# Turning a tile's exponentials before making the scores two tiles ahead, in prompt attention

## The edit

In a step of the loop, the scores of tile it + 2 are made after the turning of tile it's exponentials and no longer before it. The first two tiles' scores still come ahead of the loop, and the lists of the other engines are as they were.

```diff
             logits(0)
             logits(1)
             for it, (i, h) in enumerate(ATT):
-                if it + 2 < len(ATT):
-                    logits(it + 2)
                 pe.wait_ge(p_ready, it + 1)
                 for q0 in pt_keys(it):
                     b = 2 + (q0 // 4)
@@ -776,6 +774,8 @@
                     for j in range(q0, min(q0 + 4, i + 1)):
                         ins = pe.transpose(slot[b][:, (j - q0) * P:(j - q0 + 1) * P], pr[:, it % 2, j * P:(j + 1) * P], ident)
                     full(ins, ("PT", it, q0))
+                if it + 2 < len(ATT):
+                    logits(it + 2)
                 if it % 2 == 0:
                     if it >= 4:
                         turn_out(it // 2 - 2)
```

## What the kernel has to compute

```python
def _fox_block(q, cq, q_pos, k, v, ck, k_pos):
    s = jnp.einsum('bqhd,bkhd->bhqk', q, k).astype(jnp.float32) * (HEAD_DIM ** -0.5)
    s = s + jnp.transpose(cq, (0, 2, 1))[..., :, None] - jnp.transpose(ck, (0, 2, 1))[..., None, :]
    causal = k_pos[None, :] <= q_pos[:, None]
    s = jnp.where(causal, s, -jnp.inf)
    p = jax.nn.softmax(s, axis=-1)
    return jnp.einsum('bhqk,bkhd->bqhd', p.astype(v.dtype), v)
```

## Baseline

| what | value |
|---|---|
| median of 3 runs | 1964.19 us (1959.7 to 1966.42) |
| the profiled execution | 1968.34 us, its span 1966.5 us |
| granted TensorE clock, mean | 0.927 |
| busy over the span: PE, DVE, ACT, POOL | 89%, 41%, 23%, 12% |
| first and last scores of the attention (L745) begin | 513.9 us and 695.7 us |
| 619 to 642 us: PE, DVE, ACT busy of 23 us | 22.08, 11.42, 14.88 us |
| 550 to 573 us: PE busy of 23 us | 0.29 us, granted clock 0.60 |
| 642 to 665 us: PE busy of 23 us | 22.42 us, granted clock 1.00 |
| longest wait of POOL for forget sums (L2137) | 59.9 us, until 583.46 us |

### Its profile

The page is one execution under the profiler, slowest core; times in us unless marked ns, Lnnn a source line. Parts: engine busy times, 40 slices in busy tenths (PEclk is TensorE's granted clock), DMA queues, the critical chain, the costliest instruction groups (busy, mean ns, idle before and its releaser), DMA issues.

```text
span 1966.5 us, 25284 instructions
## 1 busy us (share of the span) xinstructions
PE 1758.3 (89%) x8880; PEld 924.5 (47%) x8880; DVE 798.9 (41%) x2439; ACT 446.4 (23%) x852; POOL 236.8 (12%) x191
## 2 busy tenths in 40 slices
PE   3899789999929987898888899999999999999985
PEld 1466554544516655564653344444434444444442
DVE  4894810014315443223372243443434444443338
ACT  1223122101416631303331111111111111111122
POOL 0000010000100004000000112222222222222210
PEclk8898679999969988899779899999999999999988
DMA  7851240001120047300154599999999999999666
GB/s 275 360 220 20 76 155 0 1 0 65 51 66 22 23 143 274 133 0 1 54 182 113 200 392 361 376 379 379 379 374 375 375 376 345 362 379 380 178 188 250
DMA packets 109752, 407.17 MB, mean 207 GB/s; under 512 B 27703, under 2 KB 38619, under 8 KB 79916
## 3 DMA queue, kind: packets, MB, share of 16 engines
q1 hardware_dynamic: 90620, 336.36, 44.5%
q0 software_dynamic: 19008, 69.21, 13.3%
HBM read 340.30 MB, written 63.78 MB: 205 GB/s over the span
## 4 chain that ended last, share of the span: by engine, by line
PE 49%; issue 6%; DVE 2%; ACT 2%; DMA 1%; POOL 0%; SPq 0%; POOLq 0%; DVEq 0%; ACTq 0%
PE psum L1030 23%; PE psum L1041 11%; PE psum L882 6%; PE psum L1009 3%; PE psum L1048 1%; PE psum L925 1%; PE psum L918 1%; PE psum L908 1%; PE psum L960 1%; DVE arena L1781 1%; ACT arena L1999 1%; DMA arena<-h_rows,arena 0%; DVE arena L1767 0%; DVE arena L1769 0%; DMA arena<-moe_rows 0%
## 5 line engine op out<-in xcount | busy, mean ns | idle before, releaser
L1030 PE MATMUL psum<-arena 128*32 128x512 f32 (+2 forms) x2016 | 463.8, 596 | 1.1 <-ACT arena L2046 1.1
L1030 PEld LDWEIGHTS psum<-arena 128*32 128x32 f32 (+2 forms) x2016 | 169.0, 139 | 241.7 <-issue 239.8
L1041 PE MATMUL psum<-arena,tail 128*32 128x512 f32 (+2 forms) x1000 | 231.6, 595 | 0.0
L1713 DVE TENSOR_TENSOR arena<-arena,psum 128x256 f32<-128x256 f32 x65 | 39.6, 609 | 339.3 <-ACT arena L2051 336.2
L2202 POOL DMA_INDIRECT moe_rows<-arena x64 | 101.3, 1583 | 576.6 <-DVE arena L1741 357.6
L1041 PEld LDWEIGHTS psum<-arena,tail 128*32 128x32 f32 (+2 forms) x1000 | 79.9, 138 | 105.3 <-issue 105.3
L882 PE MATMUL psum<-arena 128*128 128x512 f32 (+1 forms) x288 | 125.6, 598 | 0.5 <-ACT arena L1977 0.5
L2051 ACT ACTIVATE arena<-psum 128x256 f32<-128x256 f32 x65 | 24.9, 383 | 444.4 <-PE psum L1030 444.4
L714 PE MATMUL psum<-arena 128*128 128x512 f32 (+1 forms) x384 | 125.8, 491 | 0.0
L745 PE MATMUL psum<-arena 128*128 128x512 f32 (+2 forms) x192 | 76.6, 509 | 36.4 <-DVEq L1435 36.0
L882 PEld LDWEIGHTS psum<-arena 128*128 128x128 f32 (+1 forms) x288 | 69.1, 241 | 55.6 <-issue 40.4
(11 more groups left out here) (490 smaller groups left out, 2136.0 us busy)
## 6 DMA issues: line engine op xcount, KB each, us to landing
arena<-in_w_exp_gate SPq DMA_DIRECT2D x66, 1024.0 KB, 19.8
arena<-in_w_exp_up SPq DMA_DIRECT2D x66, 1024.0 KB, 25.6
arena<-in_w_exp_down SPq DMA_DIRECT2D x66, 1024.0 KB, 22.5
arena<-in_w_ada SPq DMA_DIRECT2D x12, 2048.0 KB, 9.5
arena<-in_w_ada_final SPq DMA_DIRECT2D x4, 2048.0 KB, 7.9
arena<-in_cache_k SPq DMA_DIRECT2D x32, 256.0 KB, 4.2
arena<-in_cache_v SPq DMA_DIRECT2D x32, 256.0 KB, 3.8
arena<-moe_rows SPq DMA_DIRECT2D x16, 512.0 KB, 11.3
```

The source lines that it names most:

```text
L1030: ins = pe.matmul(slot[2 + par][lo:hi, :].rearrange("p (u n) -> p u n", u=2), xTs[:, par, k, lo:hi], gu, start=(k == 0), stop=(k == KD - 1))
L1041: ins = pe.matmul(slot[1][lo:hi, n * 512:(n + 1) * 512], hTs[:, k, lo:hi], down_ring[at][:, k * D + n * 512:k * D + (n + 1) * 512], start= ...
```

## Measured

Run time stayed within half a per cent, up by 0.23%.

The median went from 1963.64 us (1957.55 to 1967.93, 18 runs) to 1967.55 us (1962.91 to 1974.69, 18 runs). The ratio of the new kernel to the old is 1.0023, 95% interval 1.0012 to 1.0034: slower by 4.5 us (2.4 to 6.7 us), a small loss, but one clear of the noise.

A forecast was written before the change was run, and what follows sets the result against it. The prediction took TensorE to bound the prompt's attention, so only its waits count: -3.3 us removed and +2.4 added over six heads, plus 0.5 us at each end, about zero. It said 1964 us, 80% between 1959.5 and 1970.5.

The forecast's parts named there:

- prediction of no change: Whole kernel: within 0.3% of the old time, chance 0.80; faster by over 0.3% 0.07, slower by over 0.3% 0.13.
- the 36 us gap: TensorE's 36.0 us wait for the third head's forget sums; said to swallow what the first two heads win or lose.
- only the old waits and new ones could count: TensorE in attention: matmuls stay the same in number and shape, so only waits matter, in six heads behind the gap.
- The new wait of 0.4 us ahead of the 1024-key tile's turning: Longest tile: 3.2 us from scores to freed bank against 2.8 us of TensorE work; 0.4 us a head, +2.4 us.
- No wait for the shorter tiles: Tiles under 1024 keys: the chain shrinks as the work does, so no wait was expected.
- The waits to be removed: TensorE's waits before turning exponentials (2.9 us) and outputs (1.5 us) go: about 0.55 us a head, -3.3 us over six.
- The ends: Restart behind the gap, turning before scoring, loses some 0.5 us; the last head, with less cover, another 0.5 us.
- The sum: Six heads: -3.3 + 2.4 = -0.9 us; with the losses at restart and last head, about zero.
- The stated way to the slower side: Shorter tiles also wait for exponentials, some 1.5 us a head, 9 us, 1973 us; slower by over 0.3% had 0.13.

## Afterwards

### Why the prediction of no change was wrong

**The main cause.** The measured loss of 4.5 us (2.4 to 6.7) comes mainly from the weighing, which now waits for VectorE's division: 10.1 us in the attention where no such wait of a matmul stood before. The scores of the tile one ahead are made one turning later; VectorE passes over them later; the division, which frees the bank the weighing fills, stands behind that pass. A head, from one turning of its 1024-key tile to the next, grew from 18.86 to 19.61 us, by 0.75 us. With the swap made only at the 768-key tile of each head, the weighing waited 1.00 us, and 0.47 of the 0.75 us a head were there. With the division put ahead of the pass in the new order, all of these waits went, the head fell to 19.05 us, and the whole kernel came to 0.9999 of the old one's time (0.9985 to 1.0013). In the old order the same move of the division changed nothing (18.85 us a head).

The 0.19 us a head that stayed go with longer waits for ScalarE's copies, 1.14 us a head against 0.58 in the old kernel; that these are the whole of it, no run shows. From VectorE's first pass behind the 36 us gap to the last output's turning, the new order with the division moved still took 2.6 us more than the old kernel's 118.28 us, which is the upper edge of what that interval allows: 0.8 us in four heads, 1.1 in the restart with its first head and 0.7 in the last head.

**The step that failed.** The prediction counted what lay between the longest tile's scores and its turning, and took the exponentials and copies as the only chain that hangs on those scores. It left out the other chain: scores, VectorE's pass, division, output bank, weighing. TensorE needs the end of that chain sooner. In the new kernel it comes to the weighing after one turning, one short scoring and the output's turning, some 1.1 us behind the scores (640.76 to 641.86), while the division ends 2.0 us behind them (642.80). The trace of the kernel before told of it: the weighing already began 0.17 us behind the division's end. The prediction said that only the old waits and new ones could count, and that holds; but it looked for new ones at one place alone, ahead of the turnings.

**The new wait of 0.4 us ahead of the 1024-key tile's turning.** The prediction's one term of loss, 2.4 us over six heads, did not show in the new kernel, because the weighing's wait of 0.99 us stands before it and hid it. With the division moved ahead of the pass it came, 0.88 us: the mechanism was right, and the size was less than half of what came. The estimate set 2.8 us of TensorE's work against 3.2 us of chain; measured in that kernel, the work from the scores' end to the end of the weighing was 2.6 us (636.93 to 639.49), and the turning began 3.4 us behind the scores (640.37).

**No wait for the shorter tiles.** Nearly right for the turnings: 0.15 us a head ahead of the 512-key tile's, 0.26 with the division moved.

**The waits to be removed.** The waits of 0.34 us ahead of a turning of exponentials and 0.24 us ahead of an output's both went, 0.58 us a head where 0.55 was said. It was also right that the 36 us gap swallows what the first two heads win or lose: VectorE's first pass behind it began at 585.92 us before and 584.25 us after, set by the arrival of the forget sums.

**The ends.** The prediction put 0.5 us on the restart behind the gap and 0.5 us on the last head. Behind the gap, TensorE turns before it scores; it came to its first weighing 2.49 us behind VectorE's first pass before and 3.33 us after, 0.84 us more. From the seventh head's long turning to the turning of the last output, 22.08 us became 23.38, +1.30 us, and the weighing's wait of 1.22 us (701.70) is in it.

**The sum.** Said: -3.3 us for the waits removed, +2.4 for the new one and about 1 for the ends, zero in all, 1964 us. Measured: four heads +3.03, the last +1.30, the restart with its first head +0.06, together +4.39 us. The restart is cheap in this pair because the granted clock over TensorE's first 6 us behind the gap was 0.72 after and 0.52 before: the stretch at the lower level (1.2 GHz) ended sooner, and the first long weighing took 2.68 us against 3.68. With the old order and the division moved it took 2.88 us, and with the new order and the division moved 3.68, so the difference does not go with the order. The Trainium skill, "TensorE: Matmul & The Clock Gate", Part 1, says that the end of the slow stretch at a start varies from run to run; these single executions behind the gap agree.

The stated way to the slower side, 1.5 us a head of waits for exponentials and 1973 us, did not come: the turnings waited 0.15 us a head. The measured 1967.55 us lay inside the range of 1959.5 to 1970.5 us, but that is in part luck: the term that made the loss was not in the sum, and the one term of loss a head that was in it did not show in the new kernel. The likeliest case was no change, and the interval of the measured loss leaves that out.

### What to carry to other kernels

When work moves later on one engine, follow every consumer of its result, through the in-order lists of the other engines: what stands behind the consumer in its list is late as well, and here it was a division of 0.29 us that held a PSUM bank. Look first at hand-overs that were already tight (0.17 us between the division's end and the weighing): a wait that the profile shows as nearly nothing is where lost slack becomes time. And a wait that is removed may uncover the next one; here, with the division moved ahead of VectorE's pass, 1.32 us of waits a head went and gave back 0.56 us.

The Trainium skill, "Perfetto Trace Analysis", section "Optimization Strategies", says: "When the matmul engine is idle waiting for other engines to finish their work, optimize those engines that are blocking the critical path to keep the matmul engine going." In these runs no instruction was made faster: a change of order in VectorE's list, the division moved ahead of the pass, was worth 0.56 us a head in the new order and nothing in the old.

### What the runs showed that was not expected

One swap of eight, the one behind the 768-key tile's turning, cost more than half of what all eight cost, 0.47 against 0.75 us a head, and the four swaps of the odd tiles 0.70 us. The first long weighing behind the idle gap (15 blocks) took 2.57 to 3.68 us in six executions, one of each kernel, with the granted clock's return: a spread as large as several of the terms argued over here. The heads behind it repeated to 0.04 us within an execution.
